# Order of work around a triangular solve: GpSimd's root steps moved behind the q units, ScalarE's quarter copies moved behind the inner copy, three projection units moved ahead of the chunk loop

## The chip, the cores and the metric

The program runs on the 8 cores of one Trainium2 chip, four cores to a die. Each core runs the same instructions on its own data, and no core waits for another. A run's time is the device time of the slowest core in microseconds (us). The profiler records one execution; its trace is that of each core, and the profile page is that of the slowest one.

## The reference

One layer of a streaming encoder with two mixers and a MLP. Cut to what matters here:

```python
qkv_c = silu(causal_conv(qkv, buf_qkv, conv_qkv_w))      # q, k, v of 4 heads, 128 wide
q, k  = l2norm(q) * 128 ** -0.5, l2norm(k)
# gated delta rule in chunks; per chunk and head:
A     = where(strict, k @ k.T * decay * beta, 0)          # strictly lower triangular
sol   = solve(eye + A, [v * beta, k * beta * exp(gc)])    # triangular solve
U     = w_v - w_k @ S                                     # S is the state before the chunk
o     = q_g @ S + P @ U
S     = S * g_last + k_t.T @ U                            # carried to the next chunk
# the rest of the layer
y_a   = (b_a * conv3(c_a * x_a)) @ w_a_out                # units c, x, b, then ao
y_b   = (rmsnorm(o) * silu(z)) @ w_b_out                  # units z, then bo
h     = x + (sigmoid(gate_a) * y_a + sigmoid(gate_b) * y_b) @ w_o
out   = rmsnorm(h + relu(rmsnorm(h) @ w_up) ** 2 @ w_down)
```

## The kernel before

Every core computes the keys and values of all rows up to its own last one, carries the state through 8 chunks of 128 rows and one of 16 rows (the running stream), and then computes the rest of the layer for its own 144 rows.

**Order.** `plan()` writes out one list of steps. Each engine walks through the whole list and issues, in this order, the part of each step that is its own. Engines meet through semaphores only, so an instruction that waits holds everything that stands behind it on its engine.

**Units.** A unit is one block of weights of 512 KB and 8 products of 128x128 by some 144 columns on TensorE (16 instructions in the trace, line L967). `take(n)` puts the next n units into the list. Their order up to the output projection is: ga and gb (gates, 16, with q units 0 to 3 between them as units 4, 7, 10 and 13), then c0 x0 b0 c1 x1 b1 ... b3 (units 20 to 31), z0 to z3, ao0 to ao3, bo0 to bo3 (unit 43). SyncE loads the weights of unit n + 4 once unit n is done.

**Banks.** A unit's result lies in a bank of PSUM until its reader has taken it: ScalarE for ga, gb, q and c, VectorE for x, b, z, ao and bo. Jobs below 16 use four banks in turn; from job 16 on there are two:

```python
bank_of = lambda job: job % 2 if N_FOUR <= job < MIX_JOB else job % 4
```

So from there each unit waits until the result of the unit but one before it has been read. The reader of x0 on VectorE multiplies it by c0 and then runs a convolution of three taps; b0's reader multiplies by the result of that.

**A q unit** goes through ScalarE and GpSimd in turn: GpSimd writes three columns of history (L1881), ScalarE copies the product (L1270) and multiplies it by four taps (L1275), GpSimd adds them (L1890), ScalarE takes a tanh (L1278), GpSimd multiplies and adds (L1892, L1895), and the next q unit may use the same buffers. Between q units ScalarE reads the gates ga and gb.

**The solve.** The chunks' matrices are cut into blocks of 32x32. `solving(0)` to `solving(10)` on VectorE invert all diagonal blocks together: a transposition, ten parts of six steps each, and two transpositions (L1538, L1541) to `inv` and `inv_t`. Two units are taken ahead of each part. After units 18 and 20 stand the steps op(0) and op(1): TensorE multiplies q by k once all q units are done, and VectorE takes the result (L1609). On VectorE op(0) stands ahead of solving(9), op(1) ahead of solving(10). On GpSimd `solving(0)` clears a small tile (L1823), takes a power of 128x36 numbers (L1828), multiplies two tiles by it and clears `tt` (L1834); only then come the q units' parts.

**The chunk loop.** Eleven ticks follow, each with the steps of `TICK_STEPS` for several chunks at once, as a pipeline. e1 and e2 multiply the 32x32 inverses by the blocks between them, e3 and e4 do the same for 64x64, and the result is `tt`, the inverse of a chunk. e5 turns v, e6 is `w_k @ S`, e7 is `U`, e8 moves the state on. ScalarE evacuates e1 (the inner copies, L1173), e3 (L1195), e4 (L1200) and e7 (`uu`, L1207), and in e1 of chunks 4 to 7 it also copies the diagonal blocks of the inverse into `tt`, four copies of 32 partitions (`set_diagonals`, L1187). For chunks 0 to 3 these are copied together in e1 of chunk 0. `FILL` says how many units a tick takes: one behind e6, or one behind e6 and one behind e3. After the loop come the last chunk steps, the normalisation of o and the ao and bo units; `FILL_END` puts 0, 1, 2 and 1 units between them, and what is left runs behind them.

Of the kernel before, what the change touches and what calls it, by code (L numbers as in the profile page):

```python
# [35 lines left out]
CH = SEQ // P  # L36
# [90 lines left out]
N_FOUR = 16  # L127
CUMULATED_AT = 6

FILL = (2, 2, 2, 1, 1, 1, 1, 1, 1, 1, 1)  # L130

SOLVE_END = 0
FILL_END = (0, 1, 2, 1)
UNITS_AFTER = ((), (4,), (4, 7))

# [40 lines left out]
def plan():  # L176
# [4 lines left out]
    def take(n):  # L181
        for _ in range(n):
            if taken[0] < N_MIX:
                steps.append(("unit", taken[0]))
                taken[0] += 1
                if taken[0] in OP_AFTER:
                    steps.append(("op", OP_AFTER.index(taken[0])))
# [38 lines left out]
    for part in range(1, 11):  # L226
        take(2)
        steps.append(("solve", part))
        if part >= 5:
            steps.append(("sample", part - 4))  # L230
    take(SOLVE_END)
    for t in range(NCH + 2):
        for n, (name, lag) in enumerate(TICK_STEPS):
            c = t - lag
            if 0 <= c <= CH and not (c == CH and name in ("e1", "e2", "e3", "e4")):
                steps.append((name, c))
            if n in UNITS_AFTER[FILL[t]]:
                take(1)
# [24 lines left out]
def build():  # L263
# [165 lines left out]
    def late(name, *shape, dt=F32):  # L429
# [56 lines left out]
    v_turned, rv_done, kt_done, ks_done, r_done, u_done, u_out, s_done, s_out_done = (sem(n) for n in (  # L486
        "v_turned", "rv_done", "kt_done", "ks_done", "r_done", "u_done", "u_out", "s_done", "s_out_done"))
# [69 lines left out]
    with ps_es, nc.Block() as block:  # L557
# [488 lines left out]
        def _(act):  # L1046
# [121 lines left out]
            def e1(c):  # L1168
                act.wait_ge(e1_done, c + 1)
                if c >= 2:  # L1170
                    act.wait_ge(e2_done, c - 1)
                for a, b in PAIRS:
                    done = nc.scalar.copy(in1[b:b + QP, c % 2, :, :],  # L1173
                                          ps[b:b + QP, 2, 0:H * QP].rearrange("p (h c) -> p h c", h=H))
                done.then_inc(in1_done, 1)
                if c == 0:
                    act.wait_ge(tt_zero, 1)
                    set_diagonals(0, 4)
                elif c >= 4:
                    act.wait_ge(u_done, c - 3)  # L1180
                    set_diagonals(c, c + 1)

            def set_diagonals(c, e):

                for q in range(P // QP):
                    p = slice(q * QP, (q + 1) * QP)
                    done = nc.scalar.copy(tt[p, c % 4:c % 4 + e - c, :, p],  # L1187
                                          inv_t[p, H * c:H * e, :].rearrange("p (c h) j -> p c h j", h=H))
                done.then_inc(diag_blocks, 1)

            def e3(c):
                act.wait_ge(e3_done, c + 1)
                if c >= 2:
                    act.wait_ge(e4_done, c - 1)
                nc.scalar.copy(t11[:, c % 2, :], ps[0:P // 2, 6, :]).then_inc(t11_done, 1)  # L1195

            def e4(c):
                act.wait_ge(e4_done, c + 1)
                n = P // 2
                nc.scalar.copy(tt[0:n, c % 4, :, n:P], ps[0:n, 7, 0:H * n].rearrange("p (h c) -> p h c", h=H)).then_inc(t_done, 1)  # L1200
# [55 lines left out]
            def unit(n):  # L1256
# [64 lines left out]
                elif kind == "dn" and part == 0 and i:  # L1321
# [4 lines left out]
                    "unit": unit, "w_hi": w_hi,  # L1326
                    "hi": split_kv, "conva": conv_first,
                    "e1": e1, "e3": e3, "e4": e4, "e7": e7, "op": op, "ob": ob, "oc": oc,
                    "end": lambda n: end()}
            for kind, n in STEPS:  # L1330
# [437 lines left out]
        def _(pool):  # L1768
# [50 lines left out]
            def solving(part):  # L1819
                if part == 0:  # L1820
                    pool.wait_ge(an_done, NC)
                    pool.wait_ge(kv_out, 2 * KV)
                    nc.gpsimd.memset(ivs_n[:, :, :], 0.0).then_inc(set_up, 1)  # L1823

                    pool.wait_ge(rk_done, 3 * NC)
                    pool.wait_ge(dve_gate, N_GATE4)
                    flat = lambda name: gate[name][:, :, :].rearrange("p c h -> p (c h)")
                    tensor(flat("rk"), flat("kss"), halfs[:, :], ALU.pow).then_inc(vk_done, 1)  # L1828
                    pool.wait_ge(vk_done, 1)
                    tensor(flat("nsb"), flat("nsb"), flat("rk2"), ALU.mult).then_inc(vk_done, 1)  # L1830
                    tensor(flat("hbeta"), flat("hbeta"), flat("rk"), ALU.mult).then_inc(vk_done, 1)
                    pool.wait_ge(kv_done, 3 * KV)
                    pool.wait_ge(xn_done, 1)
                    nc.gpsimd.memset(tt[:, :, :, :], 0.0).then_inc(tt_zero, 1)  # L1834
# [80 lines left out]
            def end():  # L1915
# [3 lines left out]
            todo = {"gates1": lambda n: gates1(), "front": lambda n: front(), "conv": conv, "tick": tick,  # L1919
                    "unit": unit,  # L1920
                    "kv": kv_step, "solve": solving, "sample": sample, "e5": e5,
                    "w_lo": w_lo, "op": op, "ov": ov, "end": lambda n: end()}
            for kind, n in STEPS:
# [57 lines left out]
```

## Time and profile before

| | |
|---|---|
| runs, us | 477.94, 476.44, 476.33; median 476.44 |
| the profiled execution, us | 477.36, with a span of 475.8 on its slowest core (7) |
| spans of the cores, us | 472.8, 475.2, 471.9, 475.7, 473.4, 473.8, 473.6, 475.8 |
| busy share of the span on core 7 | TensorE 92%, VectorE 65%, ScalarE 46%, GpSimd 33% |
| stages on core 7, by the timelines | keys and values to about 149 us, solve to 197, chunk loop to 279, ao and bo to 307, MLP to the end |

Times in the trace count from the start of a core's span. An instruction's row names the line, the operation, the tiles that it writes and reads, and in brackets how long its engine stood idle ahead of it and what ended that.

### The profile page before, as it was taken

Reading aid. Unit: us, or ns where it says so; the run is one execution under the profiler, and the core shown is the slowest. Engines: PE = TensorE matmul, PEld = TensorE weight load, DVE = VectorE, ACT = ScalarE, POOL = GpSimd, SP = SyncE. Lnnn points to the kernel's source line nnn. Section 1 sums busy time; section 2 is a strip of 40 time slices with the busy share of each in tenths; the row PEclk is TensorE's granted clock in tenths of the full one; section 3 lists DMA queues with packets and bytes.
Section 4 is the critical chain, followed back from the end, with each engine's and each line's share of the span. In section 5 each row is a group of like instructions: output and inputs, shape, how many; then the busy total and the mean of one; then the engine's idle time right before and its main releaser. Section 6 shows DMA issues by size and latency. Waiting matters only on the chain.

```text
span 475.8 us, 10477 instructions; the slowest of 8 cores (471.9 to 475.8 us)
## 1 busy us (share of the span) xinstructions
PE 437.5 (92%) x3483; PEld 415.9 (87%) x3483; DVE 311.5 (65%) x593; ACT 218.1 (46%) x494; POOL 155.9 (33%) x192
## 2 busy tenths in 40 slices
PE   5999999999999699699899999996999879999995
PEld 2998999899999598698788878995999779999995
DVE  1794867798957752635254458586887767865762
ACT  3861323477662332222422344165656557465541
POOL 1001100222215654650000001022797667446561
PEclk9799999999999999899999999997999998999999
DMA  7911011111242877252211385776667677678741
GB/s 192 311 66 46 0 45 46 44 46 45 90 114 66 274 235 221 91 180 90 90 45 46 101 275 163 226 219 225 190 212 253 197 236 226 227 241 250 245 162 50
DMA packets 22064, 72.35 MB, mean 152 GB/s; under 512 B 2936, under 2 KB 4476, under 8 KB 22012
## 3 DMA queue, kind: packets, MB, share of 16 engines
q1 hardware_dynamic: 21292, 70.84, 47.0%
q10 hardware_dynamic: 720, 0.85, 0.7%
q8 instruction: 29, 0.48, 0.5%
q14 instruction: 23, 0.19, 0.2%
HBM read 70.51 MB, written 1.17 MB: 151 GB/s over the span
## 4 chain that ended last, share of the span: by engine, by line
PE 37%; DVE 18%; DMA 12%; issue 11%; ACT 10%; POOL 9%; DVEq 1%; SPq 1%; ACTq 1%; POOLq 0%
DMA w_ring<-w_units 11%; PE ps L649 10%; PE ps L967 8%; DVE acc L1485 4%; DVE hidden_sq L1723 3%; ACT w_hi L1244 3%; POOL w_lo L1867 3%; DVE w_lo L1642 3%; POOL hidden L1913 2%; PE ps L877 2%; PE ps L850 2%; PE ps L961 2%; PE ps L656 2%; DMA kv_raw<-w_kv 2%; PE ps L772 2%
## 5 line engine op out<-in xcount | busy, mean ns | idle before, releaser
L1244 ACT CAST w_hi<-w_ring 128x1024 fp32r<-128x1024 f32 x67 | 70.0, 1047 | 24.8 <-DMA w_ring<-w_units 20.7
L1642 DVE TENSOR_TENSOR w_lo<-w_ring,w_hi 128x1024 fp32r<-128x1024 f32 x45 | 61.7, 1372 | 22.1 <-ACT w_hi L1244 21.9
L987 PE MATMUL ps<-h_scaled,w_hi 128*128 128x288 f32 x256 | 67.6, 349 | 9.1 <-DVE up_sum L1719 5.7
L967 PE MATMUL ps<-xn,w_ring 128*128 128x144 f32 (+1 forms) x512 | 69.6, 294 | 5.3 <-DMA w_ring<-w_units 2.3
L1867 POOL TENSOR_TENSOR w_lo<-w_ring,w_hi 128x1024 fp32r<-128x1024 f32 x22 | 52.6, 2390 | 63.4 <-ACT w_hi L1244 58.5
L967 PEld LDWEIGHTS ps<-xn,w_ring 128*128 128x128 f32 x512 | 66.1, 194 | 6.6 <-issue 6.2
L649 PE MATMUL ps<-x_hi,kv_hi 128*128 128x348 f32 (+1 forms) x192 | 64.0, 334 | 2.8 <-DVE x_lo L1362 2.6
L987 PE MATMUL ps<-hidden,w_hi 128*128 128x288 f32 x256 | 63.5, 340 | 1.4 <-POOL w_lo L1867 1.0
L649 PE MATMUL ps<-x_hi,kv_lo 128*128 128x348 f32 (+1 forms) x192 | 62.6, 326 | 0.0
L649 PE MATMUL ps<-x_lo,kv_hi 128*128 128x348 f32 (+1 forms) x192 | 62.5, 326 | 0.0
L987 PEld LDWEIGHTS ps<-h_scaled,w_hi 128*128 128x128 f32 x256 | 48.8, 198 | 10.9 <-issue 10.9
L988 PE MATMUL ps<-hidden,w_lo 128*128 128x144 f32 x256 | 57.8, 231 | 0.0
L988 PE MATMUL ps<-h_scaled,w_lo 128*128 128x144 f32 x256 | 56.7, 242 | 0.9 <-DVE h_scaled L1651 0.9
L988 PEld LDWEIGHTS ps<-h_scaled,w_lo 128*128 128x128 f32 x256 | 49.3, 199 | 1.1 <-issue 1.1
L987 PEld LDWEIGHTS ps<-hidden,w_hi 128*128 128x128 f32 x256 | 47.7, 188 | 2.3 <-issue 2.2
L988 PEld LDWEIGHTS ps<-hidden,w_lo 128*128 128x128 f32 x256 | 48.4, 191 | 0.0
L649 PEld LDWEIGHTS ps<-x_hi,kv_hi 128*128 128x128 f32 x192 | 36.8, 192 | 4.6 <-issue 4.5
L649 PEld LDWEIGHTS ps<-x_lo,kv_hi 128*128 128x128 f32 x192 | 37.0, 192 | 0.0
L649 PEld LDWEIGHTS ps<-x_hi,kv_lo 128*128 128x128 f32 x192 | 36.9, 192 | 0.0
L1485 DVE SCALAR_TENSOR_TENSOR acc<-pre,vec,acc 128x1043 f32<-128x1043 f32 x24 | 33.3, 1387 | 3.5 <-ACT acc L1135 1.6
L1913 POOL TENSOR_TENSOR hidden<-hidden_sq,hidden 128x144 fp32r<-128x144 f32 x32 | 28.9, 904 | 15.8 <-ACT hidden L1312 15.8
L1872 POOL TENSOR_TENSOR o_f<-o_v,minus_half 128x4 f32<-128x4 f32 (+1 forms) x2 | 2.0, 1007 | 81.3 <-DVE o_v L1624 81.3
(280 smaller groups left out, 793.2 us busy)
## 6 DMA issues: line engine op xcount, KB each, us to landing
w_ring<-w_units SPq DMA_DIRECT2D x107, 512.0 KB, 4.8
x_raw<-x_t SPq DMA_DIRECT2D x7, 520.0 KB, 13.3
kv_raw<-w_kv SPq DMA_DIRECT2D x7, 512.0 KB, 3.3
w_over_a<-w_units SPq DMA_DIRECT2D x4, 512.0 KB, 5.9
kv_raw<-w_units SPq DMA_DIRECT2D x2, 512.0 KB, 4.3
x_res<-x_t SPq DMA_DIRECT2D x1, 576.0 KB, 5.0
w_over_hi<-w_units SPq DMA_DIRECT2D x1, 512.0 KB, 4.5
w_over_lo<-w_units SPq DMA_DIRECT2D x1, 512.0 KB, 5.9
```

The costliest lines, as they stand in the source:

```text
L649: done = mm(ps[:, bank, 0:b - a], y[:, s, w], x[:, k, a:b], start=(k == 0 and n == 0), stop=(k == KD - 1 and n == 2))
L656: done = mm(ps[:, BA_BANK[g], 0:b - a], w8c[:, k, :], x[:, k, a:b], start=(k == 0 and n == 0), stop=(k == KD - 1 and n == 1))
L772: done = mm(ps[0:n, 5 + c % 2, h * P:h * P + n], kv[:, h, cols(c)], kv[:, h, cols(c)], start=True, stop=True)
L967: done = mm(ps[:, bank, 0:wide], w(k), xn[:, k, NOWN - wide:NOWN], start=(k == 0), stop=(k == KD - 1))
L987: whole = lambda: mm(ps[:, bank, 0:2 * OWN], hi[:, w], x, start=first, stop=last)
L988: rest = lambda: mm(ps[:, bank, 0:OWN], lo[:, w], x[:, 0, :], start=False, stop=False, skip_group_check=True)
L1244: nc.scalar.copy(sw_hi[m % NSPLIT][:, :], slot_of(n)).then_inc(hi_act, 1)
L1485: both(acc[:, :], pre[:, f % 2, w:w + wide], cw(H + f, w), acc[:, :], ALU.mult, ALU.add).then_inc(conv_done, 1)
L1642: tensor(sw_lo[m][:, :], slot_of(n), sw_hi[m][:, :].bitcast(F32), ALU.subtract).then_inc(lo_dve, 1)
L1723: both(hid[:, i % 3, :], up_s[:, m, :], 0.0, up_s[:, m, :], ALU.max, ALU.mult).then_inc(sq_hid, 1)
L1867: tensor(sw_lo[m][:, :], slot_of(n), sw_hi[m][:, :].bitcast(F32), ALU.subtract).then_inc(lo_pool, 1)
L1913: tensor(hidc[:, f, 1, :], hid[:, f % 3, :], hidc[:, f, 0, :].bitcast(F32), ALU.subtract).then_inc(hid_lo, 1)
```

## The change

Four things are changed. On GpSimd the power, the two products by it and the clearing of `tt` move from part 0 of the solve to part 8, behind the last q unit (unit 13, part 7). On ScalarE the four copies of chunk c's diagonal blocks move from e1 of chunk c to e3 of chunk c - 2, which is in the same tick, behind the copies of `uu` (e7) and of the 64x64 inner product (e3). Three units are taken at the end of the solve, ahead of the loop. Ticks 1 and 2 take one unit instead of two. The loop with the steps before it thus takes 36 units instead of 35, and one unit fewer is left behind the end.

```diff
-FILL = (2, 2, 2, 1, 1, 1, 1, 1, 1, 1, 1)
-
-SOLVE_END = 0
+FILL = (2, 1, 1, 1, 1, 1, 1, 1, 1, 1, 1)
+
+SOLVE_END = 3
+ROOTS_AT = 8
 FILL_END = (0, 1, 2, 1)
 UNITS_AFTER = ((), (4,), (4, 7))
...
                 if c == 0:
                     act.wait_ge(tt_zero, 1)
                     set_diagonals(0, 4)
-                elif c >= 4:
-                    act.wait_ge(u_done, c - 3)
-                    set_diagonals(c, c + 1)
 
             def set_diagonals(c, e):
...
                 if c >= 2:
                     act.wait_ge(e4_done, c - 1)
                 nc.scalar.copy(t11[:, c % 2, :], ps[0:P // 2, 6, :]).then_inc(t11_done, 1)
+                if 4 <= c + 2 < CH:
+                    act.wait_ge(u_done, c - 1)
+                    set_diagonals(c + 2, c + 3)
...
                     pool.wait_ge(an_done, NC)
                     pool.wait_ge(kv_out, 2 * KV)
                     nc.gpsimd.memset(ivs_n[:, :, :], 0.0).then_inc(set_up, 1)
-
+                if part == ROOTS_AT:
                     pool.wait_ge(rk_done, 3 * NC)
                     pool.wait_ge(dve_gate, N_GATE4)
                     flat = lambda name: gate[name][:, :, :].rearrange("p c h -> p (c h)")
```

The order of steps around the end of the solve, before and after:

```
before: ... U19 U20 op(1) solve(10) U21:x0 e1(0) U22:b0 | e2(0) U23:c1 e1(1) U24:x1 | e2(1) U25:b1 e1(2) e3(0) U26:c2 | e4(0) e5(0) e2(2) U27:x2 e1(3) e7(0) e3(1) | e8(0) ...
after:  ... U19 U20 op(1) solve(10) U21:x0 U22:b0 U23:c1 U24:x1 e1(0) U25:b1 | e2(0) U26:c2 e1(1) | e2(1) U27:x2 e1(2) e3(0) | e4(0) e5(0) e2(2) U28:b2 e1(3) e7(0) e3(1) | e8(0) ...
```

## Rows read from the trace of the kernel before

**Rows 1.** Spans and granted clock of two of the eight cores.

```profile
core 3: 475.7 us, clock 0.964
...
core 7: 475.8 us, clock 0.977
```

**Rows 2.** GpSimd in order of time, core 7: start, duration (us), instruction.

```profile
149.10 6.12 POOL L1828 TENSOR_TENSOR rk<-kss,minus_half 128x36 f32<-128x36 f32 x1
...
157.66 0.18 POOL L1881 COPY q_pre<-vec 128x3 f32<-128x3 f32 x1
...
180.97 0.63 POOL L1895 TENSOR_TENSOR q_t<-q_th,q_taps 128x128 f32<-128x128 f32 x2
```

**Rows 3.** ScalarE, first q unit, core 7.

```profile
149.60 0.27 ACT L1270 COPY q_pre<-ps 128x131 f32<-128x131 f32 x1 [0.78 <-PE ps L967]
...
157.99 1.34 ACT L1275 ACTIVATE q_taps<-q_pre,vec 128x147 f32<-128x147 f32 x4 [8.04 <-POOL q_pre L1881]
```

**Rows 4.** TensorE around the solve, core 7.

```profile
157.69 2.20 PE L967 MATMUL ps<-xn,w_ring 128*128 128x144 f32 x16 [2.29 <-DMA w_ring<-w_units]
...
162.00 18.15 PE L967 MATMUL ps<-xn,w_ring 128*128 128x144 f32 x144 [2.12 <-ACT tanh_a L1262]
...
180.99 2.20 PE L967 MATMUL ps<-xn,w_ring 128*128 128x144 f32 x16 [0.84 <-ACT tanh_b L1262]
...
197.75 0.44 PE L788 MATMUL ps<-inv_t,minus_a 32*32 32x32 f32 x16 [4.20 <-DVE inv_t L1541]
...
198.12 3.86 PE L967 MATMUL ps<-xn,w_ring 128*128 128x144 f32 x16
```

**Rows 5.** VectorE around the end of the solve, core 7.

```profile
185.11 0.69 DVE L1609 TENSOR_TENSOR o_pt<-ps,o_decay 128x512 f32<-128x512 f32 x1 [10.72 <-PE ps L897]
...
191.44 0.22 DVE L1606 TENSOR_SCALAR o_qe<-ps 128x4 f32<-128x4 f32 x2 [2.51 <-PE ps L903]
...
196.14 1.25 DVE L1541 STREAM_TRANSPOSE inv_t<-inv 128x1024 f32<-128x1024 f32 x1
...
197.55 0.16 DVE L1665 TENSOR_TENSOR u_pre<-ps,c_sb 128x16 f32<-128x16 f32 x1
...
199.19 1.55 DVE L1677 SCALAR_TENSOR_TENSOR u_acc<-u_pre,vec,u_acc 128x146 f32<-128x146 f32 x2
...
202.15 0.29 DVE L1681 TENSOR_TENSOR ya_in<-ps,u_acc 128x128 f32<-128x128 f32 x1 [1.41 <-PE ps L967]
```

**Rows 6.** TensorE in the solve, core 3.

```profile
163.10 22.71 PE L967 MATMUL ps<-xn,w_ring 128*128 128x144 f32 x160 [4.66 <-ACT tanh_a L1262]
```

**Rows 7.** Busy time by stretch, granted clock (PEclk), DMA share, GB/s; core 7.

```profile
162.00:164.00 2.00, 2.00 (x16) 2.00 (x17) 1.67 (x4) 0.52 (x3) 1.59 (x5) 1.00 0.91 348
...
198.00:200.00 2.00, 2.00 (x19) 1.96 (x14) 1.79 (x4) 1.67 (x4) 1.71 (x4) 0.52 0.00 0
```

**Rows 8.** TensorE in the solve, core 2.

```profile
158.02 2.95 PE L967 MATMUL ps<-xn,w_ring 128*128 128x144 f32 x16 [2.16 <-DMA w_ring<-w_units]
```

**Rows 9.** As rows 7, core 2.

```profile
159.00:161.00 2.00, 1.97 (x10) 1.62 (x9) 1.58 (x5) 0.79 (x3) 1.07 (x2) 0.58 1.00 326
```

**Rows 10.** ScalarE's copies in the chunk loop, core 7.

```profile
211.07 0.58 ACT L1195 COPY t_inner<-ps 64x512 f32<-64x512 f32 x1 [0.36 <-PE ps L811]
...
226.17 1.22 ACT L1187 COPY t_t<-inv_t 32x128 f32<-32x128 f32 x4
```

**Rows 11.** TensorE, state steps e8 of chunks 0 and 1, core 7.

```profile
219.35 1.13 PE L877 MATMUL ps<-u_rows,k_rows 128*128 128x128 f32 x8
...
228.36 1.13 PE L877 MATMUL ps<-u_rows,k_rows 128*128 128x128 f32 x8 [0.86 <-ACT u_rows L1207]
```

**Rows 12.** Waits by engine: total us, times, longest.

```profile
PE ps L877 <- ACT u_rows L1207: 3.5, 4, 0.9
```

**Rows 13.** TensorE, the bo units, core 7.

```profile
299.07 8.00 PE L961 MATMUL ps<-o_t,w_ring 128*128 128x144 f32 x64
```

**Rows 14.** VectorE, the last of o turned, core 7.

```profile
297.27 0.28 DVE L1635 SCALAR_TENSOR_TENSOR o_t<-ps,half_onorm,z_gate 128x64 f32<-128x64 f32 x1
```

## The prediction

> **What bounds the kernel now.** I began with the spans of the cores, then read the chain of waits from the start of the solve to the first chunks, then each engine's timeline over the same stretch on the slowest core (7) and, for TensorE, on the others, then the waits in the chunk loop, and last the timelines around the ao and bo units.
>
> In the solve three chains run side by side. VectorE inverts the blocks. It stops at op(0), where it stands idle for 10.72 us [rows 5], because op(0) needs the products behind unit 18. TensorE comes late to unit 18: its product of q0 can be copied at 149.60, but ScalarE then waits 8.04 us, to 157.99, for GpSimd's history columns [rows 3], which GpSimd writes only at 157.66, behind the power (6.12 us from 149.10) and the clearing [rows 2]. ScalarE, held there, doesn't read the gates, and TensorE finds no free bank: 2.12 us idle ahead of unit 9 at 162.00 and 0.84 ahead of unit 18 at 180.99. Another 2.29 us, ahead of unit 8 at 157.69, are a wait for weights [rows 4]. On core 3 the weights came early and the whole gap, 4.66 us, is a wait for ScalarE [rows 6]. Behind op(1), VectorE ends the inverse at 197.39 and TensorE has stood idle for 4.20 us [rows 4, 5]. Its clock is then at the lower level, 0.52 in the two microseconds from 198 [rows 7], and unit b0 takes 3.86 us where a unit takes 2.20 [rows 4].
>
> In the chunk loop, four of the state steps e8 wait for ScalarE's copy of `uu`, 3.5 us in all [rows 12]. The chain leads through the four quarter copies (1.22 us together) that stand ahead of it [rows 10].
>
> **The change part by part.** The sum is made for core 7.
>
> *The roots behind the q units.* 8.56 us of GpSimd (149.10 to 157.66) leave the head of the q chain [rows 2]. The four q units took from 157.66 to 181.60 [rows 2], so the chain itself could end by up to 8.5 us earlier. TensorE can't: unit 8 still waits for its weights until 157.69, as SyncE's loads aren't touched. From there it can run on. Unit 9 starts when unit 8 ends, at 157.69 + 2.20 = 159.89 instead of 162.00 (2.11 less), and the 0.84 at unit 18 goes, as ScalarE is through with q3 before it. Gain 2.95 us, and what is late next is TensorE itself, with units of 18.15 / 9 = 2.02 us [rows 4]. Bounds: 0, if the weights of the next units come no faster, and 8.5, the whole delay. I take 2.95, as core 7's row has its own wait for weights in it. VectorE has room to follow: it waits another 2.51 us at op(1) [rows 5]. The inverse then ends at 194.44.
>
> At part 8 the roots cost nothing. They start at the latest where q3 ends, 181.60 less 2.95, and end 8.56 later, at some 187.2. Queued behind them on GpSimd are steps of the sample's small solve, op(0)'s mask and the scaling of k, all read many microseconds into the loop. The first readers of what they write are the clearing's (ScalarE's diagonals and VectorE's e2 of chunk 0), which now come at 200 or later. Were this cover of 13 us gone, e2 would be late by what is missing.
>
> *Three units ahead of the loop.* x0, b0, c1 and now x1 stand ahead of e1 of chunk 0. b0 falls into the gap of 4.20 us. c1 waits for x0's bank, and VectorE reads x0 only behind the inverse: this read ended 0.32 us after it (197.71) [rows 5], so c1 starts some 0.46 us after the inverse. x1 waits for b0's bank, which VectorE frees behind x0's convolution (ending at 200.74, 3.35 after the inverse) and two products of 0.29 and less: x1 starts 3.9 us after the inverse, 1.25 after c1's end. The first inner product thus comes at 3.9 + 2.2 = 6.1 us after the inverse instead of 0.36. But the same six units as before lie between the inverse and e8 of chunk 0 (c1 x1 b1 c2 x2 b2 instead of b0 c1 x1 b1 c2 x2). Before, this stretch was 219.35 - 197.39 = 21.96 us [rows 5, 11], of which the units took 3.86 + 5 x 2.20 = 14.86, the wait 0.36 and the rest 6.74. After, the units take 13.2 and the rest 6.74; the waits are 0.46 and 1.25, and two more where a unit stood between a product and the copy of it and no longer does (e1 to e2 of chunk 1, e3 to e4 of chunk 0). Each of these costs one ScalarE copy of up to 0.58 us [rows 10] with its handing over; I take 0.75 and 0.9, the bounds being 0 and the 2.2 us of the unit. Together 23.3 us, a loss of 1.3.
>
> *The quarter copies.* Behind the copies of `uu` and of e3 they have all of the next tick's e8 on TensorE beside them; what is queued behind them is e4's copy, which e7 reads only after a whole unit. The wait they end, on a value a tick old, is over by then. The four waits of 3.5 us [rows 12] shrink to the handing over of a copy: I take 3.4. Bounds: 0, if e8 finds another late input, and 3.5.
>
> *One unit fewer at the end.* bo0 starts at 299.07 [rows 13] but could start once o is turned, at 297.55 [rows 14]. Each unit in the end moves up by one place and the others keep theirs, so bo0 starts at some 297.65. Gain 1.4 of the unit's 2.2; the rest is the normalisation. Bounds 0 and 2.2.
>
> Sum: -2.95 + 1.3 - 3.4 - 1.4 = -6.45 us; span 475.8 - 6.45 = 469.35. The MLP behind it is the same work started earlier. What lies around the span was 477.36 - 475.8 = 1.56: 470.9. The profiled execution lay 0.92 above the median of 476.44, so 470.0 against that.
>
> **The rivals.**
>
> *The other cores gain more and core 7's delay doesn't return.* Core 3, whose span is 475.7 [rows 1], lost 4.66 us at unit 9 and then took 22.71 us for 160 instructions that take 20.2 at core 7's rate: 7.2 us in all [rows 4, 6]. With 6 of them gone, core 3 comes to 475.7 - 6 + 0.3 - 4.8 = 465.2 and the time to 466.8 or less. (The loss of 1.3 is 0.3 there, as the first stretch ran longer at the lower clock.) For it: core 3 lost the more in the solve and yet their spans are alike, so core 7 lost time later. Against it: one execution can't tell whether that returns.
>
> *The clock falls at the new gaps.* TensorE will stand idle some 2.2 us ahead of c1 and 1.25 ahead of x1. On core 2 a gap of 2.16 us was followed by a unit of 2.95 us at a clock of 0.58 [rows 8, 9]; on core 7, gaps of 2.29 and 2.12 left it at 1.00 [rows 4, 7]. A drop costs some 1.7 us, as at b0, two drops 3.4: 472 to 473.5. The Trainium skill (TensorE: Matmul & The Clock Gate, The HAM clock gate) says that the clock falls back to the lower of its two levels when the engine has stood idle, and that where this falls differs from run to run; the rows of cores 2 and 7 agree, and by that rule neither outcome can be ruled out.
>
> *Weights bound the solve.* If TensorE merely meets later weights, the 2.95 are lost: 473. For it: the wait of 2.29; against it: nine units without a break behind 162.00 [rows 4].
>
> *The quarter copies weren't what e8 waits for.* Then the 3.4 are lost: 473.4. Against it: the row names `uu`, and only these four.
>
> *Slower: TensorE loses its clock for the whole of the first four ticks.* The units no longer stand between the small products, and if the clock stayed at the lower level, each of the units there would cost 1.7 us more. The other gains, 2.95 + 3.4 + 1.4 = 7.75, are used up by the known 1.3 and four such units; six give 480. Against it: behind 4.20 us of idleness the lower level held for one unit only [rows 4].
>
> **How the numbers follow.** The forecast as worked out has a chance of 0.45, with its own range of 468.5 to 471.5; the other cores' gain 0.2, the clock 0.18, the weights 0.06, the copies 0.06, slower 0.05. Predicted 469.8, which is the sum, rounded a little toward the first rival. The range, 465.5 to 473.8, holds the first five cases but for their ends. A difference of 0.5%, 2.4 us, is about what a measurement of this kernel can tell from none. Faster, under 474.0: 0.9; within: 0.06; slower: 0.04.
>
> **What would show it.** Right: ScalarE's taps of q0 begin by 151; no wait for tanh ahead of unit 9, and units 8 to 18 without a gap; the inverse ends 2.5 to 3.5 us earlier on core 7 and some 6 on core 3; four units stand ahead of the first inner product, the fourth waiting for VectorE; no wait of e8 over 0.3; the quarter copies beside e8; bo0 right behind the last of o. Wrong: a wait for weights ahead of units 9 to 18; a granted clock near 0.5 beyond one unit of the first ticks; e8 late for something else; or an MLP that takes longer than the earlier start gives back.

## The result and the profile after

The changed kernel takes 472.25 us (median of four runs, 470.28 to 475.77) beside 477.19 for the kernel before on the same chip. In some executions the cores of one die take some per cent longer at a lower granted clock, whatever the kernel (here the runs of 475.77 and 486.53, one of each kernel, and below one run each of e3_no_units and of e2_diag, whose profile shows it on cores 0 and 1, and some of the kernel before); these are left out of the ratios and of all times that follow. Over the three other runs the medians are 471.88 and 476.44, a fall of 4.6 us. The ratio on record is 0.9865 with an interval of 0.9825 to 0.9905; put on the 476.44 that the prediction started from, that is 470.0, a fall of 6.4. The ratio of the two medians, 0.9904, lies at the edge of the interval, so the size of the gain is known to some 2 us and no better. The profiled execution took 471.88, with a span of 470.3 on core 4, which is now the slowest; core 7, for which the prediction was worked out, has 469.0 instead of 475.8.

The first view is again that of the spans and granted clocks of the cores, which answer to [rows 1]:

```profile
core 3: 463.7 us, clock 0.983
core 4: 470.3 us, clock 0.967
...
core 7: 469.0 us, clock 0.980
```

Core 3 gained 12.0 us and core 7 only 6.8. To see where, I cut each core's timeline at six points: the first step of VectorE's solve, the end of the inverse, e8 of chunks 0, 4 and 8, and bo0. Each stage below is the mean over the eight cores of one profiled execution, with core 7's own beside it. The last stage ends at the last product of TensorE, some 4.8 us ahead of the span's end.

| stage, us | before | after | core 7 before | core 7 after | core 7, predicted change |
|---|---|---|---|---|---|
| solve, to the end of the inverse | 49.50 | 44.55 | 48.34 | 47.44 | -2.95 |
| inverse to e8 of chunk 0 | 22.54 | 24.15 | 21.96 | 23.83 | +1.3 |
| e8 of chunk 0 to e8 of chunk 4 | 36.16 | 33.27 | 36.21 | 33.31 | -3.4 |
| from there to e8 of chunk 8 | 32.55 | 32.27 | 32.55 | 32.27 | 0 |
| from there to bo0 | 10.95 | 9.59 | 10.96 | 9.59 | -1.4 |
| bo0 to the end | 167.99 | 167.50 | 171.93 | 167.66 | 0 |

**The solve.** GpSimd of core 7, in order of time: start, duration, instruction. The power and the clearing now stand behind the last q unit, and in ScalarE's row below them the taps of q0 begin at 151.10 instead of 157.99.

```profile
150.12 0.18 POOL L1882 COPY q_pre<-vec 128x3 f32<-128x3 f32 x1
...
179.71 6.14 POOL L1829 TENSOR_TENSOR rk<-kss,minus_half 128x36 f32<-128x36 f32 x1 [0.26 <-POOL inv_s L1847]
...
186.41 1.81 POOL L1835 MEMSET t_t<- 128x2048 f32 x1
```

```profile
151.10 1.34 ACT L1276 ACTIVATE q_taps<-q_pre,vec 128x147 f32<-128x147 f32 x4
```

TensorE of core 7, against [rows 4]; its last two lines, e8 and bo0, stand against [rows 11, 13]:

```profile
158.06 4.16 PE L968 MATMUL ps<-xn,w_ring 128*128 128x144 f32 x32 [1.61 <-DMA w_ring<-w_units]
163.77 10.14 PE L968 MATMUL ps<-xn,w_ring 128*128 128x148 f32 x80 [1.55 <-DMA w_ring<-w_units]
175.19 8.08 PE L968 MATMUL ps<-xn,w_ring 128*128 128x144 f32 x64 [1.28 <-DMA w_ring<-w_units]
...
191.35 4.24 PE L968 MATMUL ps<-xn,w_ring 128*128 128x148 f32 x32
198.25 5.84 PE L968 MATMUL ps<-xn,w_ring 128*128 128x148 f32 x32 [2.66 <-DVE u_pre L1666]
204.02 0.44 PE L789 MATMUL ps<-inv_t,minus_a 32*32 32x32 f32 x16
...
210.45 0.44 PE L798 MATMUL ps<-inner,inv 32*32 32x32 f32 x16 [0.88 <-ACT inner L1174]
...
215.23 0.65 PE L822 MATMUL ps<-t_inner 64*64 64x64 f32 x8 [0.82 <-ACT t_inner L1193]
...
229.67 1.13 PE L878 MATMUL ps<-u_rows,k_rows 128*128 128x128 f32 x8
...
296.55 8.08 PE L962 MATMUL ps<-o_t,w_ring 128*128 128x144 f32 x64 [0.62 <-DVE o_t L1636]
```

No wait for a tanh is left on any core, but on core 7 the wait of 2.29 for weights has become three, 4.44 us together. Idle in this stretch were 5.25 us before (2.29, 2.12 and 0.84), so 0.81 was won, and the stage is 0.90 shorter. This is a matter of the execution and not of the core: in e6_warm below, whose solve has the same order, core 7 waits for no weights and its solve takes 42.67 us, while core 5 waits 3.26 and takes 47.53. VectorE of core 7, against [rows 5], still stands at op(0) and op(1) and so follows TensorE:

```profile
185.19 0.69 DVE L1610 TENSOR_TENSOR o_pt<-ps,o_decay 128x512 f32<-128x512 f32 x1 [9.10 <-PE ps L898]
...
191.53 0.22 DVE L1607 TENSOR_SCALAR o_qe<-ps 128x4 f32<-128x4 f32 x2 [3.34 <-PE ps L904]
...
196.30 1.25 DVE L1542 STREAM_TRANSPOSE inv_t<-inv 128x1024 f32<-128x1024 f32 x1
...
197.83 0.16 DVE L1666 TENSOR_TENSOR u_pre<-ps,c_sb 128x16 f32<-128x16 f32 x1
```

On the other seven cores the solve became 4.5 to 6.6 us shorter. More than the gap of [rows 6] lay there. The windows of core 3 before (busy time of each engine, granted clock, DMA share, GB/s) show the lower level for some 6 us behind that gap:

```profile
162.00:164.00 2.00, 0.90 (x4) 0.94 (x5) 1.67 (x4) 0.69 (x3) 1.29 (x4) 0.50 0.86 327
164.00:166.00 2.00, 2.00 (x10) 2.00 (x10) 1.58 (x5) 1.43 (x6) 1.01 (x3) 0.50 0.02 6
166.00:168.00 2.00, 2.00 (x10) 2.00 (x9) 1.69 (x4) 0.26 (x1) 1.45 (x3) 0.50 0.00 0
```

Cores 1 to 6 all show the lower level somewhere between 158 and 170 before; after, no core's clock falls in these units. On core 3 after they are 9 units in 18.17 us behind a wait of 0.50, where ten took 22.71 behind one of 4.66.

**The first units of the loop.** The first inner product comes 6.47 us behind the inverse on core 7, 6.21 in the mean, where 6.1 was worked out; the two hand-overs priced at 0.75 and 0.9 show as waits of 0.88 and 0.82 (at 210.45 and 215.23 above). But the clock fell there too, which answers to [rows 7]; core 7 after:

```profile
196.00:198.00 2.00, 0.00 (x0) 0.00 (x0) 1.89 (x5) 0.00 (x0) 1.71 (x4) 1.00 0.74 223
198.00:200.00 2.00, 1.75 (x7) 1.78 (x8) 1.70 (x4) 0.00 (x0) 1.71 (x4) 0.52 0.32 129
200.00:202.00 2.00, 2.00 (x12) 2.00 (x11) 1.21 (x3) 0.00 (x0) 1.71 (x4) 0.63 0.00 0
```

Cores 1, 2, 6 and 7 lost the higher level at this place, cores 0, 3 and 5 did not, and the slowest, core 4, lost it ahead of the end of the inverse. Core 4's TensorE after, with the two waits that the prediction had priced at 0.46 behind the inverse and 1.25:

```profile
167.30 14.01 PE L968 MATMUL ps<-xn,w_ring 128*128 128x144 f32 x112 [2.03 <-DMA w_ring<-w_units]
...
187.84 0.35 PE L898 MATMUL ps<-q_t,kv 128*16 128x16 f32 x8 [0.23 <-ACT c_sb L1284]
188.12 1.34 PE L904 MATMUL ps<-con,q_squares 128*128 128x1 f32 x16
189.39 5.91 PE L968 MATMUL ps<-xn,w_ring 128*128 128x148 f32 x32
196.31 2.25 PE L968 MATMUL ps<-xn,w_ring 128*128 128x148 f32 x16 [1.01 <-DVE u_pre L1666]
199.64 2.25 PE L968 MATMUL ps<-xn,w_ring 128*128 128x148 f32 x16 [1.07 <-DVE ya_in L1683]
```

x0 and b0 take 5.91 us where they take 4.24 on core 7, with a granted clock of 0.53 from 190 to 192.

Cores 1, 4 and 6 lost the higher level once more near 214, between the small products of chunk 0 where before a unit stood. The next unit of core 1 takes 3.76 us where it takes 2.23 on core 7:

```profile
213.64 3.76 PE L968 MATMUL ps<-xn,w_ring 128*128 128x144 f32 x16
```

The kernels that still have a unit in that place (the kernel before and all those below but e6_warm) show no core at the lower level between 210 and 226; e6_warm shows three.

**The quarter copies.** ScalarE of core 7 in the tick that answers to [rows 10]: `uu` is copied as soon as e7 is there, then e3's product, and only then the diagonals.

```profile
228.72 0.59 ACT L1208 COPY u_rows<-ps 128x512 f32<-128x512 f32 x1 [0.50 <-PE ps L866]
229.72 0.58 ACT L1193 COPY t_inner<-ps 64x512 f32<-64x512 f32 x1 [0.41 <-PE ps L812]
230.33 1.22 ACT L1185 COPY t_t<-inv_t 32x128 f32<-32x128 f32 x4
```

In the waits of core 7's TensorE (total, times, longest) the line of [rows 12] is gone. What is left of e8 there is one wait of 0.3; above it stand the waits for weights in the solve and the wait of c1 for VectorE:

```profile
PE ps L968 <- DMA w_ring<-w_units: 4.4, 3, 1.6
...
PE ps L968 <- DVE u_pre L1666: 2.7, 1, 2.7
...
PE ps L878 <- issue: 0.3, 1, 0.3
```

### The profile page after: what moved, and what is told of

Read it like the earlier page. It is cut to its first block, busy times and chain, and to the rows that moved or that the text cites. A ratio compares the mean times of both kernels' runs of the same rounds, so it can differ in the third digit from the quotient of the medians.

```text
span 470.3 us, 10477 instructions; the slowest of 8 cores (461.9 to 470.3 us)
## 1 busy us (share of the span) xinstructions
PE 440.1 (94%) x3483; PEld 419.4 (89%) x3483; DVE 313.2 (67%) x593; ACT 218.7 (46%) x494; POOL 153.6 (33%) x192
## 4 chain that ended last, share of the span: by engine, by line
PE 64%; DVE 13%; DMA 9%; issue 6%; ACT 4%; POOL 3%; DVEq 1%; SPq 0%; POOLq 0%; ACTq 0%
PE ps L650 20%; PE ps L968 10%; PE ps L988 10%; DMA w_ring<-w_units 6%; PE ps L989 4%; DVE w_lo L1643 3%; PE ps L866 2%; PE ps L878 2%; DMA x_raw<-x_t 2%; PE ps L851 2%; PE ps L657 2%; DVE hidden_sq L1724 2%; POOL w_lo L1868 2%; PE ps L773 2%; PE ps L769 2%
## 5 line engine op out<-in xcount | busy, mean ns | idle before, releaser
L968 PEld LDWEIGHTS ps<-xn,w_ring 128*128 128x128 f32 x512 | 67.3, 197 | 6.1 <-issue 5.9
```

The costliest lines, as they stand in the source:

```text
L968: done = mm(ps[:, bank, 0:wide], w(k), xn[:, k, NOWN - wide:NOWN], start=(k == 0), stop=(k == KD - 1))
```

## The experiments

Seven kernels were run, the first four together (the kernel before: a median of 477.57), the last three together (477.44). Times are medians, and the stages are means over the eight cores of one execution, to be read against the table above; those of e2_diag are the means of cores 4 to 7 (before, these four: 49.67, 22.65, 36.16, 10.95).

| kernel | us | ratio and interval | solve | inverse to e8(0) | e8(0) to e8(4) | e8(8) to bo0 |
|---|---|---|---|---|---|---|
| e1_roots | 471.91 | 0.9881 (0.9854 to 0.9908) | 44.67 | 22.45 | 36.18 | 10.95 |
| e2_diag | 473.71 | 0.9914 (0.9892 to 0.9936) | 48.80 | 22.32 | 33.15 | 10.95 |
| e3_no_units | 468.47 | 0.9815 (0.9792 to 0.9838) | 44.83 | 22.38 | 33.16 | 10.96 |
| e4_one_unit | 467.02 | 0.9775 (0.9753 to 0.9797) | 44.07 | 20.84 | 33.29 | 9.58 |
| e5_turn_split | 465.59 | 0.9743 (0.9716 to 0.9770) | 43.58 | 21.18 | 33.27 | 9.58 |
| e6_warm | 469.58 | 0.9840 (0.9798 to 0.9882) | 44.52 | 23.73 | 33.19 | 9.59 |
| e7_all | 466.53 | 0.9769 (0.9745 to 0.9793) | 43.54 | 21.04 | 33.19 | 9.59 |

**e1_roots: the roots alone.** To the kernel before:

```diff
+ROOTS_AT = 8
...
-
+                if part == ROOTS_AT:
```

> Only GpSimd's roots are moved behind the q units; diagonals and units stay as before. Theory (TensorE is freed from ScalarE's wait, and then limited by its own units and here and there by weights): the inverse ends 3 to 6 us earlier than before, 4.8 in the mean over the cores; the stretch from the inverse to the first state step is as before (some 22 us); time 471.5 to 473.5. Rival (weights bound the solve): the gaps ahead of units 9 to 18 become waits for weights, the inverse ends within 1 us of before, time 475.5 to 477.

The solve becomes 4.83 us shorter in the mean and nothing else moves. But core 7's solve is 48.32 instead of 48.34. Its TensorE and the windows beside it:

```profile
158.31 24.92 PE L968 MATMUL ps<-xn,w_ring 128*128 128x144 f32 x176 [2.88 <-DMA w_ring<-w_units]
```

```profile
158.00:160.00 2.00, 1.69 (x7) 1.72 (x8) 1.58 (x5) 0.33 (x1) 1.29 (x4) 0.50 1.07 311
160.00:162.00 2.00, 2.00 (x10) 2.00 (x9) 1.69 (x4) 0.00 (x0) 1.35 (x4) 0.50 0.77 199
162.00:164.00 2.00, 2.00 (x11) 2.00 (x10) 1.58 (x5) 0.29 (x1) 0.00 (x0) 0.50 0.33 109
```

A wait for weights has taken the place of the wait for the gates, and the lower level behind it took the rest: the same 176 instructions take 21.91 us on core 7 of e4_one_unit, where the clock stays up. So what the roots give depends on when the weights come to the core in that execution: nothing here, 3.1 to 6.9 us on the other seven.

**e2_diag: the quarter copies alone.** To the kernel before, in e1 and in e3:

```diff
-                elif c >= 4:
-                    act.wait_ge(u_done, c - 3)
-                    set_diagonals(c, c + 1)
...
+                if 4 <= c + 2 < CH:
+                    act.wait_ge(u_done, c - 1)
+                    set_diagonals(c + 2, c + 3)
```

> Only the four quarter copies of chunks 4 to 7 are moved behind the copies of uu and of e3. Theory: the four waits of e8 (3.5 us in all) shrink to 0.1 to 0.2 each, each of four ticks is 0.8 us shorter, the loop from the first state step to the last 3.1 us shorter, solve and end as before; time 473 to 474. Rival (e8 finds another late input, the state or the scaled k): the ticks keep their 9 us and the time stays at 476 to 477.

The four ticks lose 2.9 to 3.1 us on each core, and the kernel 3.86 by the medians. The copies were what e8 waited for.

**e3_no_units: both, and the units as before.** To the changed kernel:

```diff
-FILL = (2, 1, 1, 1, 1, 1, 1, 1, 1, 1, 1)
+FILL = (2, 2, 2, 1, 1, 1, 1, 1, 1, 1, 1)
...
-SOLVE_END = 3
+SOLVE_END = 0
```

> Roots and quarter copies as in the changed kernel, but the units stand as before (two in ticks 0 to 2, none taken at the solve's end). Theory (the three units save 1.4 us at the end and lose about as much ahead of the first inner product): within 1 us of the changed kernel, mean span of the cores some 466; from the inverse to the first state step 22 to 23 us instead of 24, the end 1.4 us longer. Rival (the units fill idle time of TensorE, 2.2 us each): 3 us or more slower than the changed kernel, at 474 to 476.

Without its third part, the units, the change is no slower, and by the middle of the intervals 0.5% faster: 0.9815 against 0.9865 (they overlap from 0.9825 to 0.9838, and the two were timed beside different runs of the kernel before). By the stages the unit move brings 1.37 ahead of bo0 and 0.28 in the later ticks, and costs 1.77 behind the inverse and 0.11 in the first ticks: 0.23 lost.

**e4_one_unit: one unit ahead of the loop instead of three.** To the changed kernel, as e3_no_units but with

```diff
-SOLVE_END = 3
+SOLVE_END = 1
```

> As the changed kernel, but one unit is taken at the solve's end and ticks 0 to 2 take two, so x0 and b0 stand ahead of the first inner product and c1 and x1 behind it; the loop still takes 36 units. Theory (the changed kernel loses by c1 and x1 waiting for VectorE ahead of that product, and by two bare hand-overs in ticks 1 to 3): the first inner product comes 0.4 us after the inverse instead of 5 to 6.7, and the first state step some 21.5 us after it instead of 24; 2 to 3 us faster than the changed kernel, time 467.5 to 470. Rival (TensorE is the bound, and the same units only change places): within 1 us of the changed kernel.

Only x0 and b0 then stand ahead of the first inner product, so nothing ahead of it waits for VectorE's reading of x0, and the stage is 3.3 us shorter than after and 1.7 shorter than before, while bo0 keeps the 1.4. TensorE of core 3 there, with its clock at 1.00 throughout:

```profile
186.25 4.24 PE L968 MATMUL ps<-xn,w_ring 128*128 128x148 f32 x32
192.83 0.44 PE L789 MATMUL ps<-inv_t,minus_a 32*32 32x32 f32 x16 [2.34 <-DVE inv_t L1542]
193.25 2.25 PE L968 MATMUL ps<-xn,w_ring 128*128 128x148 f32 x16
```

The first product follows the inverse by 0.36 as before, but the gap is 2.34 us instead of the 4.20 of [rows 4]. Six units stand between the inverse and e8 of chunk 0 in all these kernels. Before, the clock is at the lower level behind the gap on all eight cores; here it falls on cores 2 and 4, whose stage is 21.95 and 21.81, and the other six have 20.33 to 21.00. The prediction's own parts without any wait or drop, 13.2 + 6.74 + 0.36, make 20.3.

**e5_turn_split: the weights.** On SyncE one load waits for the turning of a matrix, and the weights stand behind it. This kernel is e4_one_unit with that wait and its load three steps later:

```diff
                     sp.dma_start(turn_a, an[0:SLEN, CH, :, 0:SLEN]).then_inc(turn_out, 16)
+                if (kind, n) == ("solve", 4):
                     sp.wait_ge(turn_out, 16)
                     sp.wait_ge(kv_out, 2 * KV)
                     sp.dma_start(ivs[:, :, :], turn_a.rearrange("i h c -> h i c")).then_inc(ivs_in, 16)
```

> The kernel with one unit at the solve's end, and SyncE waits for the first half of the sample's turn in part 4 of the solve instead of part 1, so the loads of units 8 to 11 can be issued from some 149 us on, as their slots come free. Theory (the waits for weights ahead of units 8 and later come from SyncE standing at that wait for 2 to 4 us): no wait for weights ahead of unit 8, the solve 1 us shorter in the mean (43 instead of 44.1 us), 0.5 to 1.5 us faster than the kernel with one unit. Rival (the rate of the transfers is what is short, with all cores loading): the waits move to a later unit, the solve keeps its 44 us and the time its 467.

Only half of it came. SyncE's queue of core 7 (start, duration, instruction), first e4_one_unit and then e5_turn_split, shows that four loads of weights are issued from 0.8 us behind the first turning transfer's start instead of 2.4:

```profile
149.02 0.68 SPq L604 DMA_DIRECT2D turn_a<-minus_a  x1
151.01 0.33 SPq L607 DMA_DIRECT2D inv_s<-turn_a  x1
151.43 4.58 SPq L565 DMA_DIRECT2D w_ring<-w_units  x4
```

```profile
148.25 0.68 SPq L604 DMA_DIRECT2D turn_a<-minus_a  x1
149.03 6.20 SPq L565 DMA_DIRECT2D w_ring<-w_units  x4
```

Unit 8 no longer waits, but a later one does; TensorE of core 7, first in e4_one_unit, then here (where the first row begins at the view's edge):

```profile
157.20 21.91 PE L968 MATMUL ps<-xn,w_ring 128*128 128x144 f32 x176 [1.59 <-DMA w_ring<-w_units]
```

```profile
147.72 15.12 PE L969 MATMUL ps<-xn,w_ring 128*128 128x148 f32 x120
164.25 14.01 PE L969 MATMUL ps<-xn,w_ring 128*128 128x144 f32 x112 [1.42 <-DMA w_ring<-w_units]
```

Ahead of unit 8 six cores wait for weights in e4_one_unit, none here and none in e7_all, which has the same order. Summed over the solve the waits for weights are 1.14 us in the mean of the cores in e4_one_unit, 0.92 here and 0.54 in e7_all. The solve is 0.5 shorter, and 465.59 is the best time of all, though its interval overlaps that of e4_one_unit.

**e6_warm: the clock.** The changed kernel, with b0 computed a second time into a free bank, so that TensorE works through the gap ahead of c1. Nothing reads the second result; it adds one unit of work.

```diff
-                    for k in range(KD):
-                        done = mm(ps[:, bank, 0:wide], w(k), xn[:, k, NOWN - wide:NOWN], start=(k == 0), stop=(k == KD - 1))
+                    for b in (bank, 7) if n == 22 else (bank,):
+                        for k in range(KD):
+                            done = mm(ps[:, b, 0:wide], w(k), xn[:, k, NOWN - wide:NOWN], start=(k == 0), stop=(k == KD - 1))
```

> The changed kernel, and TensorE computes unit b0 twice, the second time into a bank that nobody reads then, so that 2.2 us of the idle time ahead of c1 are busy; nothing waits for it. Theory (the spread from 22.7 to 25.7 us between the inverse and the first state step is the clock, which falls in that gap): the granted clock stays at 1.00 ahead of the first inner product, the stretch takes 22.7 us on nearly all cores, 1.4 us less in the mean than in the changed kernel. Rival (the clock falls for what stands ahead of it, the small products of op(1), or the spread has another source): 24 us in the mean as before.

Behind the inverse the clock now stays at 1.00 on all eight cores, where it had fallen on four. TensorE of core 1, first after and then in e6_warm:

```profile
194.93 5.96 PE L968 MATMUL ps<-xn,w_ring 128*128 128x148 f32 x32 [2.86 <-DVE u_pre L1666]
```

```profile
188.00 6.20 PE L969 MATMUL ps<-xn,w_ring 128*128 128x148 f32 x48
194.90 2.25 PE L969 MATMUL ps<-xn,w_ring 128*128 128x148 f32 x16 [0.70 <-DVE u_pre L1667]
198.22 2.25 PE L969 MATMUL ps<-xn,w_ring 128*128 128x148 f32 x16 [1.06 <-DVE ya_in L1684]
```

But at the full clock x1 has to wait for b0's bank, so c1 and x1 end 5.57 us behind c1's start instead of 5.96: half or more of what the drop costs lies in that wait. Over the cores it is 5.70 to 5.96 with the drop and 4.73 to 5.57 without. The stage gets only 0.4 shorter and not 1.4, as there are drops at other places too: right behind op(1)'s products on cores 2, 5 and 7, ahead of the inverse's end, and between 210 and 218 on cores 0, 3 and 5. The kernel's gain over the changed one (0.9840 against 0.9865) is within both intervals. That the gap is what brings the clock down behind the inverse can be counted over more kernels. Leave out the cores whose clock fell behind op(1) already: with a gap of 2.2 to 3.1 us (the changed kernel, e4_one_unit, e5_turn_split) 9 of 19 cores fell, with 0.35 to 1.33 (e6_warm, e7_all) none of 10.

**e7_all: e5_turn_split with the second b0.**

> One unit at the solve's end, the later wait for the turn and b0 computed twice. Theory: the gains of the two others add up; from the inverse to the first state step 20.4 us on all cores (instead of 20.3 to 22.0), the solve some 43 us, time 465 to 466.5. Rival (the second b0 delays op or the first inner product, or draws on the transfers): no faster than the kernel with one unit, 467.

466.53 against 465.59, with intervals that overlap: no gain. Five cores keep the higher level from 180 to 226, but on cores 4, 6 and 7 it fell behind op(1), and there the second b0 is still running when the inverse is done (the first inner product comes 1.57 us behind it instead of 0.36).

## Why the prediction was right or wrong

**The time.** 469.8 was predicted and 472.25 measured, inside the range (a fall of 4.6 us by the medians and 6.4 by the ratio, where 6.6 was forecast); the direction and most of the mechanisms held. On core 7 the sum of -6.45 came out as -6.8 in its span, and that is luck: the solve gave 2.05 less and the units cost 0.6 more, the copies gave 0.5 less than foreseen, 0.28 came in the later ticks, the solve began 1.06 later, and 4.27 us were won behind bo0, where 0 was expected. The five stages that the change was made for gave 3.6 us on core 7 and 6.9 to 10.9 on the other cores. Core 7 had been slow behind bo0: its last stage was 171.93 us before, against 165.87 to 168.29 elsewhere. TensorE there waited 5.7 us for VectorE's `up_sum`, 1.7 to 4.0 on the other cores; what made VectorE late was not followed. After, cores 2 and 4 have 169.7, and in e1_roots core 2 has 172.27. So a delay of some microseconds falls on one core or another from execution to execution, and in seven of the eight (e2_diag aside) the slowest core has the longest or second longest last stage. A sum made for the core that happened to be slowest holds this delay without knowing it; the prediction's first rival said so of core 7, and there it came true, but cores 2 and 4 then carried a delay of their own.

**The roots** (step: "-2.95, what is late next is TensorE itself"). The mechanism held: the q taps begin at 151.10 on core 7, the tanh waits are gone, and no engine waits for GpSimd's moved steps. The size was wrong for each core. Core 7 got 0.90, and its inverse ended at 197.55 instead of the 194.44 worked out, as weights were late next there. The waits for weights at 163.77 and 175.19 are one of the prediction's own signs of being wrong, and the rival "weights bound the solve" came true on core 7 (4.44 us of waits). Core 4, with 2.69, still got 4.47 shorter. e5_turn_split and e7_all show that a later order on SyncE's queue takes part of these waits away. The other cores got 4.5 to 6.6, as the rival on them foresaw (some 6 on core 3, measured 6.35). Part of that was the clock: core 3's units came from 2.27 us each to 2.02.

**The units** (step: "a loss of 1.3"). 23.3 us was worked out for the stage. The three cores whose clock stayed up have 22.67, 23.01 and 23.56, so waits and counts were sized well: 6.1 us to the first product, measured 5.31, 5.65 and 6.20 on these three. The mean is 24.15, as the rival "the clock falls at the new gaps" came true: on four cores behind the gap of 2.66 to 3.09 us ahead of c1, and on cores 1, 4 and 6 once more near 214, for some 1.5 us. That second place is the one the rival "slower" named, small products without units between them, but it held for one unit and not for four ticks. e6_warm shows the cause for the drop ahead of c1: with work in the gap, no core drops there. It costs about 0.9 us, not the 1.7 of the rival (c1 and x1 together take 5.86 in the mean of the four cores, 5.0 over the five cores of e6_warm on which both waits show), as the wait ahead of x1 hides the rest. The rule of the Trainium skill (TensorE: Matmul & The Clock Gate, The HAM clock gate) that was named beside this rival agrees with the trace in that cores with the same gap differ (2.66 us on core 5 and 3.12 on core 3 left it at 1.00, 2.66 on core 7 did not). The drops behind op(1) follow no such gap, with no idle time over 0.23 us ahead of them, and stood in no rival.

**The quarter copies** (step: "3.4"). 2.8 to 3.1 on every core: the wait of e8 was read rightly, its end is worth some 0.5 less; e2_diag shows it alone. A tick of 9.05 us became 8.29 there.

**The end** (step: "1.4"). 1.37, and bo0 starts 0.14 us behind the last of o (296.13 and 0.28). Another 0.28 between e8 of chunks 4 and 8 was not foreseen. It belongs to the units, as e3_no_units keeps the 32.55; by what path they bring it was not tried.

**Against the parts.** The net of the unit move, priced at -0.1 (1.3 and -1.4), is +0.23 by the stages of e3_no_units, and e4_one_unit shows that one unit ahead instead of three makes it a gain: 3.1 us by the stages behind the inverse, 1.5 in the time (468.47 to 467.02, with intervals that just meet). The prediction did see both waits for VectorE, but did not ask whether fewer units would avoid them.

## What to carry to other kernels

Work out a stall's removal on several cores, and ask of each what is late next: here the same edit gave 0.9 us where weights were late and 6 where they were not, and which core had late weights changed from one execution to the next. Work that fills an engine's gap pays only up to the first piece that itself waits for what ended the gap; the piece behind it turns the gap into a delay. And a gap's price has two parts, its length and the time at the lower clock behind it. The second can be as large as the first (on core 7 of e1_roots a wait of 2.88 us, and 24.92 instead of 21.91 us for the units behind it) and falls on some cores only.

## What the runs showed of the hardware

TensorE's clock fell to its lower level with no idle time of note ahead of it: behind op(1)'s 16 products of one column (1.34 us, the longest idle time near them 0.23) the next two units took 5.91 us instead of 4.24 (core 4 after; core 7 of e4_one_unit). In the nine profiled executions this place shows it on 18 of 72 cores, on none of them with an idle time over 0.23 us in the 9 us ahead, at 1.2 to 1.7 us for the units that stand right behind; which cores, differs from run to run. And behind a wait the lower level lasts unequally long: some 3 to 4 us behind the gap of 2.66 on core 7 after, some 6 us behind the 2.88 in e1_roots and the 4.66 before. Of these drops only the one behind the inverse was undone by an experiment; what brings the clock down behind op(1) stays open.
